# The z projection of a gated delta-rule block: token-major at the head of the mixer stage, instead of channel-major among the attention matmuls

**Profile.** How to read it: one execution, slowest core, us unless ns; L and a number is a source line. 1 busy time by engine, 2 the same in 40 slices (tenths; PEclk the granted TensorE clock), 3 DMA queues, 4 the chain that set the end, 5 groups by cost and what they waited for, 6 DMA issues and landing times.

```text
span 2962.8 us, 50848 instructions
## 1 busy us (share of the span) xinstructions
PE 2867.0 (97%) x19568; PEld 2452.3 (83%) x19568; DVE 2018.8 (68%) x3827; ACT 1107.3 (37%) x1776; POOL 86.4 (3%) x96
## 2 busy tenths in 40 slices
PE   8998999998999999999999999988999999999997
PEld 7886998886996468899999999865889999999986
DVE  4765884765774339997666666773799766666667
ACT  2523552432552211234444444430224444444443
POOL 0012000022000000000000000000000000000000
PEclk9999999999999999999999999999999999999999
DMA  5205883304883124424555455653352455555564
GB/s 195 100 17 197 313 312 118 126 18 152 327 326 114 60 100 147 150 81 173 183 183 184 183 184 183 243 186 140 129 174 81 163 183 183 183 183 183 183 231 153
DMA packets 79281, 498.27 MB, mean 168 GB/s; under 512 B 9264, under 2 KB 13744, under 8 KB 22320
## 3 DMA queue, kind: packets, MB, share of 16 engines
q1 hardware_dynamic: 70080, 477.73, 44.3%
q10 hardware_dynamic: 9072, 18.72, 1.8%
HBM read 485.92 MB, written 10.49 MB: 168 GB/s over the span
## 4 chain that ended last, share of the span: by engine, by line
PE 89%; DVE 9%; issue 1%; ACT 1%; POOL 1%; DMA 0%; DVEq 0%; SPq 0%; ACTq 0%; POOLq 0%
PE bank L841 24%; PE bank L853 23%; PE bank L887 7%; PE bank L521 4%; PE bank L2023 4%; PE bank L2032 4%; PE bank L671 3%; PE bank L1964 2%; PE bank L1822 2%; PE bank L738 1%; PE bank L1851 1%; PE bank L2072 1%; PE bank L600 1%; DVE sb L2272 1%; DVE sb L2265 1%
## 5 line engine op out<-in xcount | busy, mean ns | idle before, releaser
L853 PE MATMUL bank<-peer_pass_high,peer_pass_hidden 128*128 128x512 f32 x1472 | 495.5, 397 | 0.0
L841 PE MATMUL bank<-peer_pass_high,ring_r 128*128 128x256 f32 x1456 | 416.2, 286 | 0.0
L841 PE MATMUL bank<-peer_pass_high 128*128 128x256 f32 x1456 | 413.5, 284 | 0.0
L841 PE MATMUL bank<-hT_r,peer_pass_high 128*128 128x256 f32 x1456 | 411.1, 282 | 0.0
L951 DVE TENSOR_TENSOR ring_r<-ring,peer_pass_high 128x1024 fp32r<-128x1024 f32 x184 | 225.5, 1226 | 222.4 <-ACT peer_pass_high L1539 222.4
L853 PEld LDWEIGHTS bank<-peer_pass_high,peer_pass_hidden 128*128 128x128 f32 x1472 | 278.1, 189 | 58.8
L1539 ACT ACTIVATE peer_pass_high<-ring 128x1024 fp32r<-128x1024 f32 x184 | 195.4, 1062 | 304.5 <-DMA ring<-in_experts 303.7
L853 PE MATMUL bank<-ring_r,peer_pass_hidden 128*128 128x512 f32 x736 | 292.8, 398 | 0.0
L841 PEld LDWEIGHTS bank<-peer_pass_high 128*128 128x128 f32 x1456 | 276.8, 190 | 9.0
L841 PEld LDWEIGHTS bank<-hT_r,peer_pass_high 128*128 128x128 f32 x1456 | 277.1, 190 | 7.7
L841 PEld LDWEIGHTS bank<-peer_pass_high,ring_r 128*128 128x128 f32 x1456 | 276.7, 190 | 0.0
(11 more groups left out here) (354 smaller groups left out, 5345.9 us busy)
## 6 DMA issues: line engine op xcount, KB each, us to landing
ring<-in_experts SPq DMA_DIRECT2D x256, 1024.0 KB, 4.8
ring<-in_w SPq DMA_DIRECT2D x137, 1024.0 KB, 4.8
sb<-in_w_mod SPq DMA_DIRECT2D x48, 1024.0 KB, 6.7
sb<-spill SPq DMA_DIRECT2D x36, 256.0 KB, 5.0
spill<-sb ACTq DMA_DIRECT2D x10, 512.0 KB, 6.6
sb<-in_ln ACTq DMA_DIRECT2D x8, 512.0 KB, 5.0
spill<-sb ACTq DMA_DIRECT2D x32, 128.0 KB, 1.8
sb<-in_post ACTq DMA_DIRECT2D x4, 512.0 KB, 4.7
```

The lines of the kernel that those rows point to most:

```text
L841: m = pe.matmul(ps[u][:, 0:S], w, h[:, kt, :], start=(kt, i) == (0, 0), stop=(kt, i) == (KT - 1, 2))
L853: m = pe.matmul(ps[4 + 2 * tb + half][:, :], g[:, t], w, start=False, stop=False, skip_group_check=True)
```

**Timings so far.**

- median of 3 runs (lowest, highest): 2964.65 us (2964.6, 2968.39)
- the profiled execution: own time, span: 2964.6 us, 2962.8 us
- busy: PE, PEld, DVE, ACT, POOL: 97%, 83%, 68%, 37%, 3% of the span
- mixer stage of layer 0 up to the attention: from 16.5 to 103.7 us
- attention of layer 0: from 103.7 to 137 us
- scan and output projection of layer 0: from 194 to 251 us
- granted TensorE clock, 105 to 115, 115 to 125, 125 to 131 us: 0.89, 0.94, 1.00 of full speed
- a 1 MB weight slot, from issue to landing: 4.8 us (median)

**Computes.**

```python
h = rms_norm(x, pre_mix_w[l])
u = h @ w_in[l]
(u_conv, dq, dk, dv, gqkv, gz, b_f, b_b, a_f, a_b) = jnp.split(u, offs, axis=-1)   # gz and dv: 384 columns each
y_conv = conv_module(u_conv, ...)
y_diff = diff_attention(dq, dk, dv, ...)
y_delta = gated_deltanet(gqkv, gz, b_f, b_b, a_f, a_b, ...)
y = jnp.concatenate([y_conv, y_diff, y_delta], axis=-1) @ w_out[l]
x = x + rms_norm(y, post_mix_w[l])
# then a feed-forward with its own norms
...
# in gated_deltanet(qkv, z, b_f, b_b, a_f, a_b, conv_w, A_log, norm_w):
qkv = jax.nn.silu(depthwise_conv(qkv, conv_w))
...
o = rms_norm(o_f + o_b, norm_w) * jax.nn.silu(z.astype(f32).reshape(B, S, H, D))
```

**Change tried.** The z weights move from their own two slots into the first ones: a slot now holds two rows of 128 of z, ba and dv (792 columns) where it held four of ba and dv (408 columns), so these take four slots instead of two, and the layer has 18 slots as before. TensorE computes z and ba together (`zb`, 408 columns) for both token blocks, then dv (384 columns), with tokens on the partitions, ahead of cg. `z_half` goes. ScalarE takes Silu of z right out of the bank; VectorE multiplies the scan's normalised output by it before the transposes; ScalarE instead of VectorE copies the transposed result out. The Silu of c moves to the head of the stage.

```diff
@@ -49,8 +49,7 @@
 NEG = -3.4e38
 
 
-MIX_SLOTS, FF_SLOTS = 2 + 12 + 4, F_FF // P
-Z_SLOTS, Z_BANK, BD = 12, 4, 24 + 384
+MIX_SLOTS, FF_SLOTS = 4 + 10 + 4, F_FF // P
 LAYER_SLOTS = MIX_SLOTS + FF_SLOTS
 FF_RING = MIX_SLOTS % RING
 MLA_SLOTS, QK_SLOTS, EXPERTS, POOL_SLOTS = 12, 8, 128, 9
@@ -180,7 +179,7 @@
 
 def layer_jobs():
     j = [(("h", i), "act" if i % 2 == 0 else "dve") for i in range(4)]
-    j += [(("bd", tb), "act") for tb in range(TB)]
+    j += [(("zb", tb), "act") for tb in range(TB)] + [(("dv", tb), "act") for tb in range(TB)]
     j += [("cg", "act"), ("ca", "dve"), ("gc", "dve"), ("gl", "act")]
     for i in range(5):
         j += [(("s", i), "act")] + [(("gr", g), "dve") for g in range(2 * i, min(2 * i + 2, GRP))]
@@ -207,7 +206,7 @@
     for n in range(4):
         j += [(("v", n), "dve")] + [(("qs", n), "dve")] * (n > 0)
         j += [(("kv", n, dr), "dve") for dr in range(2)] * (n < 3) + [(("ao", n), "dve")]
-    j += [(("yx", i), "dve") for i in range(2)]
+    j += [(("yx", i), "act") for i in range(2)]
     j += [(("h2", i), "dve") for i in range(4)]
     j += [("mod", "act")]
     return j
@@ -409,7 +408,7 @@
     k.cxc, k.crs = shaped(at(23808, 512), 2, S), at(24320, S)
     k.o2 = shaped(at(9216, 768), TB, 384)
     k.sT = b.take(9, S)
-    k.zsT = b.take(3, S)
+    k.zs = b.take(TB, 384)
     k.Kn, k.Vn = b.take(TB, 384), b.take(TB, 384)
     k.o = k.Kn
     k.kbg, k.kdec, k.vb = b.take(2, TB, 384), b.take(2, TB, 384), b.take(2, TB, 384)
@@ -501,20 +500,22 @@
     J.evac(pe, ("h", 3), lay)
 
     slots = []
-    for tb in range(TB):
-        b = J.give(pe, ("bd", tb), lay)
-        for kt in range(KT):
-            if len(slots) < 2 and kt % 4 == 0:
-                slots.append(slot(k, pe, "mix", kt // 4, lay))
-            m = pe.matmul(ps[b][:, 0:BD], k.hT[:, kt, tb * P:(tb + 1) * P], slots[kt // 4][:, (kt % 4) * BD:(kt % 4 + 1) * BD],
-                          start=kt == 0, stop=kt == KT - 1)
-            if tb == 1 and kt == 3:
-                m.then_inc(k.weights_used, 1)
-        m.then_inc(J.filled, 1)
+    for name, c0, n in (("zb", 0, 408), ("dv", 408, 384)):
+        for tb in range(TB):
+            b = J.give(pe, (name, tb), lay)
+            for kt in range(KT):
+                if len(slots) < 4 and kt % 2 == 0:
+                    slots.append(slot(k, pe, "mix", kt // 2, lay))
+                m = pe.matmul(ps[b][:, 0:n], k.hT[:, kt, tb * P:(tb + 1) * P],
+                              slots[kt // 2][:, (kt % 2) * 792 + c0:(kt % 2) * 792 + c0 + n],
+                              start=kt == 0, stop=kt == KT - 1)
+                if name == "dv" and tb == 1 and kt in (1, 3, 5):
+                    m.then_inc(k.weights_used, 1)
+            m.then_inc(J.filled, 1)
     rel.owe()
 
     def project(i, key):
-        w = slot(k, pe, "mix", 2 + i, lay)
+        w = slot(k, pe, "mix", 4 + i, lay)
         b = J.give(pe, key, lay)
         for half in range(1 if key == ("s", 4) else 2):
             for kt in range(KT):
@@ -593,22 +594,8 @@
                 rel.pay(m)
         m.then_inc(J.filled, 1)
 
-    def z_half(i):
-        t, part = i // 2, i % 2
-        w = slot(k, pe, "mix", Z_SLOTS + t // 2, lay)
-        for kt in range(part * KT // 2, (part + 1) * KT // 2):
-            m = pe.matmul(ps[Z_BANK + t][:, 0:S], w[:, (t % 2) * D + kt * P:(t % 2) * D + (kt + 1) * P], k.hT[:, kt, :],
-                          start=kt == 0, stop=kt == KT - 1)
-            if kt % 4 == 0:
-                rel.pay(m)
-        if part == 1:
-            m.then_inc(k.z_filled.sem, 1)
-            if t > 0:
-                rel.owe()
-
     for m_ in range(4):
         score(m_)
-    z_half(0)
     wait(k.rn_ready)
     for i, tiles in enumerate(NORM_TILES):
         b = J.give(pe, ("lb", i), lay)
@@ -617,7 +604,6 @@
         m.then_inc(J.filled, 1)
     for m_ in range(4, 6):
         score(m_)
-    z_half(1)
 
     def attend(h):
         J.evac(pe, ("ar", h), lay)
@@ -636,8 +622,6 @@
                     head, tok, at = slice(hp * 64, hp * 64 + 64), slice(tb * P + par * 64, tb * P + par * 64 + 64), tb * PAIRS + p
                     m = pe.matmul(ps[banks[hp]][par * 64:par * 64 + 64, at * 64:at * 64 + 64], k.sT[head, base + p, tok],
                                   k.sT[head, 3 + p, tok], start=True, stop=True)
-                    if (tb, p) == (0, 0):
-                        rel.pay(m)
                     if (tb, p) == (TB - 1, PAIRS - 1) and (hp, par) in ((0, 1), (1, 0)):
                         m.then_inc(J.filled, 1)
 
@@ -656,8 +640,6 @@
             attend(h - 1)
         for m_ in range(2 * h + 6, min(2 * h + 8, NMAP)):
             score(m_)
-        if h < 4:
-            z_half(2 + h)
     chunk_pairs("qk", 0)
     attend(DH - 1)
 
@@ -782,8 +764,6 @@
                 m = pe.matmul(ps[b][rows, h * HD:(h + 1) * HD], k.AQT[rows, GH * groups().index((dr, tb)) + h, :],
                               k.v[rows, h * HD:(h + 1) * HD], start=True, stop=True)
         m.then_inc(J.filled, 1)
-        if n == 0:
-            wait(k.z_read)
         if n < 3:
             out_kt(OUT_ORDER[n])
 
@@ -1077,7 +1057,7 @@
     st.link(v.tensor_scalar(k.lam[:, 6:7], k.row[:, R_INIT:R_INIT + 1], -1.0, 1.0, ALU.mult, ALU.add))
     v.tensor_tensor(k.sub[:, :], k.vec[:, V_SUB:V_SUB + 1], k.lam[:, 6:7], ALU.mult).then_inc(k.sub_ready.sem, 1)
 
-    J.evac(v, ("bd", 1), lay)
+    J.evac(v, ("zb", 1), lay)
     st.link(v.tensor_tensor(k.ga[:, :, :], k.ba[:, :, 12:24], bc(k.row[:, R_DTB:R_DTB + 12].unsqueeze(1), TB, 12), ALU.add))
     st.link(v.tensor_scalar(k.gb[:, :, :], k.ga[:, :, :], -1.0, None, ALU.mult))
     v.tensor_tensor(k.gb[:, :, :], k.ga[:, :, :], k.gb[:, :, :], ALU.min).then_inc(k.gate_arg.sem, 1)
@@ -1305,13 +1285,8 @@
     v.tensor_reduce(k.onorm[:, :], shaped(k.o2.rearrange("p a b -> p (a b)"), 12, HD), AX.X, ALU.add).then_inc(k.o_ss.sem, 1)
     wait(k.o_rstd)
     o = k.o.rearrange("p a (h e) -> p (a h) e", e=HD)
-    v.tensor_tensor(o, o, bc(k.onorm[:, :].unsqueeze(2), 12, HD), ALU.mult).then_inc(k.o_ready.sem, 1)
-    wait(k.z_read)
-    for i in range(2):
-        n = 2 if i == 0 else 1
-        b = J.take(v, "dve", ("yx", i), lay)
-        v.scalar_tensor_tensor(k.hT[:, 5 + 2 * i:5 + 2 * i + n, :], shaped(ps[b][:, 0:n * S], n, S), k.vec[:, V_DN:V_DN + 1],
-                               k.zsT[:, 2 * i:2 * i + n, :], ALU.mult, ALU.mult).then_inc(J.read["dve"], 1)
+    st.link(v.tensor_tensor(o, o, bc(k.onorm[:, :].unsqueeze(2), 12, HD), ALU.mult))
+    v.tensor_tensor(k.o[:, :, :], k.o[:, :, :], k.zs[:, :, :], ALU.mult).then_inc(k.o_ready.sem, 1)
     dve_post(k, v, st, lay, 0, k.y_acc, k.x_mixed)
     dve_diag_rstd(k, v, lay, 2, 0)
     u_low, v_low = dve_halves(k, v, k.FF)
@@ -1407,13 +1382,18 @@
         a.activation(dst, n(ps[b]) if callable(n) else ps[b][:, 0:n], func, **kw).then_inc(J.read["act"], 1)
 
     for tb in range(TB):
-        b = J.take(a, "act", ("bd", tb), lay)
-        sa.done(a.activation(k.ba[:, tb, :], ps[b][:, 0:24], ACT.Copy))
-        a.activation(k.dv[:, tb, :], ps[b][:, 24:BD], ACT.Copy).then_inc(J.read["act"], 1)
+        b = J.take(a, "act", ("zb", tb), lay)
+        sa.done(a.activation(k.zs[:, tb, :], ps[b][:, 0:384], ACT.Silu))
+        if tb == 0:
+            a.wait_ge(k.c_loaded, 16)
+            a.activation(k.cs[:, :], k.cin[:, 0:16], ACT.Silu).then_inc(k.c_ready, 1)
+        a.activation(k.ba[:, tb, :], ps[b][:, 384:408], ACT.Copy).then_inc(J.read["act"], 1)
+    for tb in range(TB):
+        copy(("dv", tb), k.dv[:, tb, :], 384)
     wait(k.gate_arg)
     sa.link(a.activation(k.ge[:, :, :], k.gb[:, :, :], ACT.Exp))
     sa.done(a.activation(k.ge[:, :, :], k.ge[:, :, :], ACT.Ln, bias=1.0))
-    J.evac(a, ("bd", 1), lay)
+    J.evac(a, ("zb", 1), lay)
     sa.done(a.activation(k.beta[:, :, :], k.ba[:, :, 0:12], ACT.Exp, scale=-1.0))
     a.activation(k.negA[:, :], k.row[:, R_ALOG:R_ALOG + 12], ACT.Exp).then_inc(k.gate_exp.sem, 1)
     wait(k.lam_arg)
@@ -1434,8 +1414,6 @@
             a.activation(k.ekd[:, :, :], k.ekd[:, :, :], ACT.Exp).then_inc(k.gc_exp.sem, 1)
     wait(k.sconv)
     sa.link(a.activation(k.sT[:, :, :], k.sT[:, :, :], ACT.Silu))
-    a.wait_ge(k.c_loaded, 16)
-    a.activation(k.cs[:, :], k.cin[:, 0:16], ACT.Silu).then_inc(k.c_ready, 1)
     a.activation(k.sq[:, :, :], k.sT[:, 0:6, :], ACT.Square).then_inc(k.sq_ready.sem, 1)
 
     def heads(i):
@@ -1504,9 +1482,9 @@
                  lambda t: shaped(t[:, 0:BLOCKS], GH, CHUNK), scale=-1.0)
     wait(k.conv_lin)
     a.activation(k.hT[:, 0:2, :], k.cxc[:, :, :], ACT.Silu).then_inc(k.conv_out.sem, 1)
-    for t in range(3):
-        wait(k.z_filled, t + 1)
-        a.activation(k.zsT[:, t, :], ps[Z_BANK + t][:, 0:S], ACT.Silu).then_inc(k.z_read.sem, 1)
+    for i in range(2):
+        n = 2 if i == 0 else 1
+        copy(("yx", i), k.hT[:, 5 + 2 * i:5 + 2 * i + n, :], lambda t, n=n: shaped(t[:, 0:n * S], n, S), scale=k.vec[:, V_DN:V_DN + 1])
```

(9 more changed lines are left out.)

**Estimate beforehand.** TensorE was taken to set the pace up to the attention, VectorE within it. Per layer 10.5 - 1.6 + 0.9 + 0.9 = 10.7 us, twice 21 us: 2986 us, range 2979 to 2994.

**After the run.** The kernel now needs 1.1% more time.

The changed kernel took 2997.47 us (median of 4; 2992.75 to 3003.36), the kernel before 2966.52 us (median of 4): a ratio of 1.0107, 95% interval 1.009 to 1.0124, or 31 us more. The profiled execution took 2999.87 us, with a span of 2998.0 us.

A forecast was written before the change was run, and what follows sets the result against it.

The forecast's parts named there:

- The products at the head: Ahead of cg and ca, on TensorE's path: 384 more columns in each of 16 matmuls cost 10.5 us more per layer.
- The wait for weights: At cg: first slots released only in the last pass, load issued some 3.9 us before it is wanted; 0.9 us per layer.
- The attention: VectorE sets the pace; without z matmuls, 0.7 us from small gaps and 0.9 us from the last z half, together 1.6 us gained.
- this risk: In the attention: idle TensorE may drop to the lower clock, lengthening scores and transposes by a few us a layer; not summed.
- The end of the scan: Before the transposes: one more 128x768 VectorE product, 0.96 us, while ScalarE's copies replace 1.14 us of VectorE; 0.9 us per layer.
- The strongest way to the other side: TensorE sets the attention's pace: 13.1 us return per layer, later clock stays full; -3 us, 2961 us; faster given 0.04.

**Why the prediction was wrong.**

The forecast was 2986 us, 21 us more than before, in a range of 2979 to 2994; the change measured 2997.47 us, 31 us more. The direction and the largest term were right; the step on the attention was wrong, in sign.

**The main cause.** The z products left a place from which taking them away gives nothing back and went to one where each column counts. Some 70% of the loss of 31 us is the work at the head: a pass of 384 columns for both token blocks, added there to the kernel before, cost 21.7 us (2987.35 against 2965.64). Most of the rest is TensorE's clock in the attention: the kernel before without 21 of the 24 z matmuls of each layer was slower, 2974.04 against 2965.64 us, with the granted clock of the attention down from 0.95 to 0.62 and 0.56. And with 24 matmuls that nobody reads put back among the heads of each layer, the changed kernel went from 2999.03 to 2990.51 us, on one chip.

**The products at the head: 10.5 us a layer expected, 10.3 measured.** The forecast scaled the time of the 408-column products and put all of it on TensorE's path. The extra pass alone lengthened the stretch up to the first score from 87.1 to 97.4 us. This step was right.

**The wait for weights: 0.9 us a layer expected, 0.98 measured.** The four first slots are now released only in the `dv` pass, so the weights of cg come late. This was read rightly from the landing time of a slot, 4.8 us; in the changed kernel the whole stretch up to the first score grew by 11.6 us, 1.2 to 1.3 us more than by the pass alone.

**The attention: a gain of 1.6 us a layer expected, a loss of 2.2 and 4.3 us measured.** This is the step that failed. The argument was that VectorE sets the pace of this stretch, so that with fewer matmuls TensorE would merely have slack and two small gaps would close. It took the speed of the matmuls that stay as given. The granted clock fell from 0.95 to 0.61 and 0.54, and these matmuls took nearly twice as long: a group of four transposes 1.12 us instead of 0.60, eight score products 2.08 instead of 1.14, eight head products 1.81 instead of 1.00.

There was no slack to take that up, because the two engines were level. In the kernel before, VectorE stood still for only 0.49 us between 104.89 and 130.99 us (0.21 and 0.28 us, where the forecast counted on 0.7), so there was little to gain. But the chain of waits through its attention (from each instruction back to what released it) runs over TensorE for 94% of the time, 38% of it in the z matmuls. Without the 13.1 us of z matmuls, 19.4 of TensorE's 32.5 busy us remain; at half speed that would be 38.8 us (an estimate from these two numbers), more than the whole stretch of 33.1 us. Measured were 31.99 and 34.29 busy us. So in layer 0 of the changed kernel VectorE set the pace from 117 to 129.7 us, and behind that, for most of the time, TensorE did, at half clock: VectorE waited 0.91 and 0.67 us for scores and 3.04 us for the chunk products, where it had waited 0.28 and 1.89 us.

The forecast did name this risk, "a few us a layer", but left it out of the sum. The rows before gave a reason to put it in: the granted clock stood at 0.89 and 0.94 in two stretches of the attention with the z matmuls in place, and it fell to 0.50 from 113 to 116 us and was back at 1.00 at 117 us. In the changed kernel it fell at about the same point of the work, around the products with 12 rows and the scores behind them, and came back only after 26 us. What the z matmuls do for the clock, whether by filling TensorE's pauses or by using the whole array, these kernels don't separate. In the kernel without 21 of the z matmuls TensorE waited only 1.5 us in the attention of layer 0, never longer than 0.5 us, and the clock stayed at 0.50 from 112 to 136 us all the same.

Between the forecast and the measured attention lie 3.8 and 5.9 us, 9.7 us together, about the 10 us that were missing. (Against the forecast, what else grew or shrank in the traces sums to some 4 us, about as much as the two profiled executions lie off their medians, 2.4 us above and 1.9 us below.)

The Trainium skill, "TensorE: Matmul & The Clock Gate", section "What's actually happening", says that the throttled clock is the default and that activity releases it, and that only half and full rate were seen in the three kernels measured for it. On the levels the trace agrees: 0.50 for 26 us on end in the changed kernel, and values in between only where the stretch holds both levels (0.82 and 0.85 at its two ends). On the release the busy time of a profile is no guide here: TensorE showed 8.00 busy us of the 8 between 130 and 138 us, at 0.50. The section "A second HAM failure mode: psum-queue depth-cycling" of the same page tells of frequent short pauses between groups of matmuls, with which the clock goes to and fro between the levels. That agrees in part: the waits of TensorE in this attention were short, 1.43 us at most in the two layers, but the clock did not go to and fro, it stayed down.

**The end of the scan: 0.9 us a layer expected, 0.87 measured.** The second VectorE product of 128x768 took 0.96 us ahead of the transposes, and ScalarE's two copies (1.05 us) replaced VectorE's 1.14 us. In layer 1 it was 0.84 us. Right too.

**The strongest way to the other side** was that TensorE sets the pace of the attention, so that all 13.1 us of z matmuls in a layer come back and the time falls to 2961 us. (Its sum has only one of the two terms of 0.9 us; with both it would be 2963 us.) Its first half was nearly so, as the chain of 94% shows, but the clock did not stay full: with 21 of the 24 z matmuls of a layer left out nothing came back. What their removal would give at full clock no run shows.

**What is left.** The stretch from `w` to the end of the scan grew by 4.2 and 4.5 us, of which 0.9 are the new end. Most of the rest is a fall of the clock in the first step of the scan: its granted clock was 0.76 and 0.67, before 1.00 and 1.00. It isn't bound to this change: the kernel before with only the extra pass at the head shows it in both layers (0.76, 0.77). A second measurement of the changed kernel had a stretch of 47.1 us in layer 1, as short as before, with the clock at 1.00, and the kernel before with the extra pass and without the 21 z matmuls kept 1.00 in both layers. It is given back in part: in the changed kernel the stretch ahead of it was 1.8 us shorter in layer 0, and that between the feed-forward transposes of layer 0 and the start of layer 1 took 212.2 instead of 214.3 us. Why the clock falls there in some executions and not in others stays open. The new slots and the new end were not measured alone either: the kernel before with the extra pass and without the 21 z matmuls took 2990.81 us, 25.2 us more than before, and its interval overlaps that of the full change.

**What to carry to other kernels.**

Work that TensorE does while another engine sets the pace can be worth more than nothing: look at the granted clock of the stretch before counting its removal as free. If it is already under full, price the remaining matmuls at half speed as the bad case, and compare with the length of the stretch; here 38.8 us stood against 33.1. Moving work costs by where it goes, not by how much it is: products that gave nothing back when they left the attention came to their full 10 us a layer at the head, where TensorE waited for only 1.0 us before. To tell a clock effect from a scheduling effect, leave the work out in one kernel and put unread work back in another: here 21 matmuls less in each layer took 8.4 us more, and 24 more took 8.5 us less.

**What the runs showed of the hardware.**

Fewer matmuls took longer: with 21 matmuls a layer left out of the kernel before, the attention went from 33.1 to 36.3 and 38.3 us, and TensorE's busy time in it from 32.5 to 34.7 and 36.9 us, at a granted clock of 0.62 and 0.56. No wait of TensorE in it was longer than 0.5 us.

A clock that has fallen comes back sooner or later depending on the work around it: in the attention of layer 0 it was at 0.50 for some 3 us before the change and for 26 us after it, though TensorE was busy for 23.33 of these 26 us.

The executions of the changed kernel seem to spread more than those of the one before, 2992.18 to 3006.5 us in 34 against 2964.6 to 2969.37 in 4; but nine of the kernel before on another chip ran from 2963.22 to 2973.0 us, so how much more stays open.
